# Reordering the router's ranks, the first token gather and the transposes of h in a two-layer mixture-of-experts kernel

## The edit

The two rank products move ahead of the second token tile's `up` product of the shared expert, which is no longer split around them. VectorE counts the windows before it takes the ranks, and normalises the gate weights before it multiplies the shared expert's h. Of the first eight gathered chunks ScalarE takes 0, 1, 2 and 4 and VectorE 3, 5, 6 and 7 (before: the even ones and the odd ones). In each pair h is transposed ahead of the second part of the scatter and signalled by itself; the next pair's selection is transposed after the second gather, behind a wait for ScalarE's copy of h, and is signalled by a new count, `st_full`.

```diff
@@ -188,6 +188,9 @@
 
 
         scratch = ring[:, 2:4, :].rearrange("p a n -> p (a n)")
+
+        FIRST_TAKES = {0: ("xg_even", 1), 1: ("xg_even", 2), 2: ("xg_even", 3), 4: ("xg_even", 4),
+                       3: ("xg_odd", 1), 5: ("xg_odd", 2), 6: ("xg_odd", 3), 7: ("xg_odd", 4)}
 
         def view(at, n):
             return scratch[:, at:at + n]
@@ -353,7 +356,7 @@
 
         L = [dict((n, sem(f"{n}_{l}")) for n in (
...
-        "ht_full", "ht_copied", "st_copied",
...
+        "ht_full", "st_full", "ht_copied", "st_copied",
...
              for l in range(2)]
 
         def value(stage):
@@ -1060,9 +1063,8 @@
                 shared(1, 0, [1])
                 shared(0, 1).then_inc(sh_gate, 1)
                 open_sums()
-                shared(1, 1, [0])
                 ranks()
-                shared(1, 1, [1]).then_inc(sh_gu, 1)
+                shared(1, 1).then_inc(sh_gu, 1)
 
                 pe.wait_ge(rest_ready, NT * (l + 1))
 
@@ -1104,12 +1106,13 @@
                         pe.wait_ge(S["xg_odd"], oct * 4 + 4)
                     else:
 
-                        pe.wait_ge(S["xg_odd"], oct * 4 + 1)
+                        pe.wait_ge(S["xg_even"], oct * 4 + 2)
                     for s, v in slots:
                         pe.wait_ge(S[f"gu_in{s}"], v * 32)
                     for k in range(KD):
                         if piecewise:
-                            pe.wait_ge(S[("xg_even", "xg_odd")[k % 2]], oct * 4 + (k // 2 + 1))
+                            by, nth = FIRST_TAKES[k]
+                            pe.wait_ge(S[by], oct * 4 + nth)
                         if late is not None and k == KD // 2:
                             pe.wait_ge(S[late[0]], late[1])
                         for b, (s, _) in enumerate(slots):
@@ -1167,14 +1170,14 @@
                     gather(3, s_bank[1], 0)
                     pe.wait_ge(S["xg_even"], oct * 4 + 1)
                     gather(4, bank[0], 0)
-                    pe.wait_ge(S["xg_even"], oct * 4 + 2)
+                    pe.wait_ge(S["xg_even"], oct * 4 + 3)
                     gather(5, s_bank[0], 0)
-                    pe.wait_ge(S["xg_odd"], oct * 4 + 2)
+                    pe.wait_ge(S["xg_odd"], oct * 4 + 1)
                     gather(6, s_bank[1], 0)
-                    pe.wait_ge(S["xg_even"], oct * 4 + 3)
+                    pe.wait_ge(S["xg_even"], oct * 4 + 4)
                     gather(7, bank[0], 0)
                     pe.wait_ge(S["selg_ready"], w * PAIRS + 1)
-                    pe.wait_ge(S["xg_odd"], oct * 4 + 3)
+                    pe.wait_ge(S["xg_odd"], oct * 4 + 2)
                     turn_sel(s_bank[0]).then_inc(S["sel0_full"], 1)
 
                     gate_up(oct, slots_of(w, 0), 0, 0, piecewise=True)
@@ -1207,20 +1210,16 @@
                         scatter_strips(0, 1 - half).then_inc(S["strips_done"], 1)
                     if not last:
                         gather_ahead(oct + 1, 2 * j, 1 - buf)
-                        if not (first and j == 0):
-                            pe.wait_ge(S["strips_done"], w * (PAIRS - 1) + (o * 4 + j))
-                            scatter_strips(1, 1 - half)
-                        ins = turn_h(at)
-                    else:
-                        ins = turn_h(at)
+                    turn_h(at).then_inc(S["ht_full"], 1)
+                    if not (first and j == 0):
                         pe.wait_ge(S["strips_done"], w * (PAIRS - 1) + (o * 4 + j))
                         scatter_strips(1, 1 - half)
+                    if not last:
+                        gather_ahead(oct + 1, 2 * j + 1, 1 - buf)
                     if not (last and j == 3):
                         pe.wait_ge(S["selg_ready"], at + 2)
-                        ins = turn_sel(bank[1])
-                    ins.then_inc(S["ht_full"], 1)
-                    if not last:
-                        gather_ahead(oct + 1, 2 * j + 1, 1 - buf)
+                        pe.wait_ge(S["ht_copied"], at + 1)
+                        turn_sel(bank[1]).then_inc(S["st_full"], 1)
                     down(at, slots, half)
 
                 def shared_down():
@@ -1468,14 +1467,15 @@
                     act.wait_ge(S["ht_full"], at + 1)
                     turned(half, 0).then_inc(S["ht_copied"], 1)
                     if not (last and j == 3):
+                        act.wait_ge(S["st_full"], w * (PAIRS - 1) + (o * 4 + j + 1))
                         turned(half, 1).then_inc(S["st_copied"], 1)
                     split_y(at)
 
                 with act.Fori(0, windows) as w:
                     take_xg(w * OCTS, 0, 0, bank[0])
+                    take_xg(w * OCTS, 1, 0, bank[1])
                     take_xg(w * OCTS, 2, 0, s_bank[0])
                     take_xg(w * OCTS, 4, 0, bank[0])
-                    take_xg(w * OCTS, 6, 0, s_bank[1])
                     act.wait_ge(S["sel0_full"], w + 1)
                     turned(1, 1, s_bank[0]).then_inc(S["sel0_copied"], 1)
                     with act.Fori(0, 3) as h:
@@ -1880,16 +1880,19 @@
                 dve.engine_nop().then_inc(picked_ready, 1)
                 w = full((l, "rank"))
                 r2 = w[:, 0:128].rearrange("p (t e) -> p t e", t=NT)
-                link(stt(rank, r2, 1000.0, picked, ALU.add, ALU.mult))
 
                 def count_windows():
 
-                    free(dve.tensor_reduce(nwin_f[:, 0:1], w[:, 128:256], AX.X, ALU.max), (l, "rank"))
-                    copied((l, "rank"))
+                    link(dve.tensor_reduce(nwin_f[:, 0:1], w[:, 128:256], AX.X, ALU.max))
                     link(ts(nwin_f[:, 1:2], nwin_f[:, 0:1], float(SEATS), 1.0, ALU.is_gt, ALU.add))
                     link(stt(nwin_f[:, 2:3], nwin_f[:, 0:1], 2.0 * SEATS, nwin_f[:, 1:2], ALU.is_gt, ALU.add))
                     link(stt(nwin_i[:, :], nwin_f[:, 0:1], 3.0 * SEATS, nwin_f[:, 2:3], ALU.is_gt, ALU.add))
                     dve.engine_nop().then_inc(routed, 1)
+
+                def take_ranks():
+
+                    free(stt(rank, r2, 1000.0, picked, ALU.add, ALU.mult), (l, "rank"))
+                    copied((l, "rank"))
 
                 def make_sel(o, buf):
 
@@ -1931,10 +1934,11 @@
                     multiply(at, half)
                     if not last:
                         take_xg(oct + 1, 2 * j + 1, 1 - buf, bank[0])
+                        dve.wait_ge(S["st_full"], w * (PAIRS - 1) + (o * 4 + j + 1))
                         make_gated(oct + (1 + j // 2), (buf, 1 - buf)[j // 2], o * 4 + (j + 2), (j + 2) % 4)
                     elif j < 2:
 
-                        dve.wait_ge(S["ht_full"], at + 1)
+                        dve.wait_ge(S["st_full"], w * (PAIRS - 1) + (o * 4 + j + 1))
                         make_gated(oct + 1, buf, o * 4 + (j + 2), j + 2)
                     if j == 2 and more:
 
@@ -1958,24 +1962,25 @@
                     make_gated((w + 1) * OCTS + 1, 0, 0, 0)
 
                 count_windows()
+                take_ranks()
                 make_sel(0, 0)
+                link(tt(gate_w, score, picked, ALU.mult))
+                link(dve.tensor_reduce(wsum[:, 0:2], gate_w, AX.X, ALU.add))
+                link(dve.reciprocal(wsum[:, 2:4], wsum[:, 0:2]))
+                for t in range(NT):
+                    link(ts(gate_w[:, t, :], gate_w[:, t, :], wsum[:, 2 + t:3 + t], 2.5, ALU.mult, ALU.mult))
                 dve.wait_ge(sh_silu, l + 1)
                 dve.wait_ge(sh_gu, l + 1)
                 for j in range(2):
                     ins = tt(h_sh[j], s_bank[1][:, j * T:(j + 1) * T], h_sh[j], ALU.mult)
                 ins.then_inc(sh_h, 1)
-                link(tt(gate_w, score, picked, ALU.mult))
-                link(dve.tensor_reduce(wsum[:, 0:2], gate_w, AX.X, ALU.add))
-                link(dve.reciprocal(wsum[:, 2:4], wsum[:, 0:2]))
-                for t in range(NT):
-                    link(ts(gate_w[:, t, :], gate_w[:, t, :], wsum[:, 2 + t:3 + t], 2.5, ALU.mult, ALU.mult))
                 make_gated(1, 0, 0, 0)
                 windows = dve.value_load(nwin_i[0:1, 0:1], min_val=1, max_val=4)
                 with dve.Fori(0, windows) as w:
                     oct = w * OCTS
-                    take_xg(oct, 1, 0, bank[1])
                     take_xg(oct, 3, 0, s_bank[1])
                     take_xg(oct, 5, 0, s_bank[0])
+                    take_xg(oct, 6, 0, s_bank[1])
                     take_xg(oct, 7, 0, bank[0])
                     dve.wait_ge(S["sel0_full"], w + 1)
                     make_gated(oct + 1, 0, 1, 1)
```

(2 more changed lines are left out.)

## What the kernel has to compute

```python
def moe_ffn(x, w_router, router_bias, w_gate, w_up, w_down, ws_gate, ws_up, ws_down):
    # 64 experts, 8 of them for each token, chosen in 4 of 8 groups
    scores = sigmoid(x @ w_router); choice = scores + router_bias
    ...                                   # group mask, then the 8 best experts
    w = scores at the chosen experts; w = w / sum(w) * 2.5
    for each expert e, for its tokens xb:
        y += ((silu(xb @ w_gate[e]) * (xb @ w_up[e])) @ w_down[e]) * w
    shared = (silu(x @ ws_gate) * (x @ ws_up)) @ ws_down
    return routed + shared
x = layer_norm(ALPHA * x + moe_ffn(x), g, b)
```

## Where the time went without the edit

| | before |
|---|---|
| median of 3 runs | 1285.91 us |
| profiled execution, its own time | 1287.45 us |
| its span | 1285.3 us |
| PE busy | 1223.8 us (95%) |
| DVE busy | 383.3 us (30%) |
| ACT busy | 293.9 us (23%) |
| DMA, moved and mean rate | 449.43 MB, 350 GB/s |
| chain that ended last, by engine | PE 72%, DMA 22%, DVE 3%, issue 1%, ACT 1% |
| mean granted clock of TensorE | 0.995 |

### Profiler output for the unedited kernel

One profiled execution on the slowest core, in us unless ns is written; L12 is line 12 of the kernel. 1 busy time (PEld: TensorE's weight loads), 2 busy tenths in 40 slices (PEclk: granted clock), 3 DMA queues, 4 the chain that ended last, 5 costly groups with the idle time before them and its releaser, 6 DMA issues.

```text
span 1285.3 us, 16835 instructions
## 1 busy us (share of the span) xinstructions
PE 1223.8 (95%) x6523; PEld 578.0 (45%) x6526; DVE 383.3 (30%) x860; ACT 293.9 (23%) x731; POOL 23.6 (2%) x37
## 2 busy tenths in 40 slices
PE   8999999999999989998999999999999999989986
PEld 4666663444444333343344547534444443333332
DVE  2675652221212212111233446321212212212114
ACT  0354331221222211121201233221122222212111
POOL 1100000000000000000000000000000000000000
PEclk9999999999999999999999999999999999999998
DMA  9940589999999999999984128799999999999994
GB/s 326 297 140 2 240 285 395 422 421 421 421 420 421 421 421 421 420 421 416 373 311 182 66 75 355 270 420 422 420 422 420 422 420 421 421 422 420 421 414 155
DMA packets 72407, 449.43 MB, mean 350 GB/s; under 512 B 7536, under 2 KB 7664, under 8 KB 25488
## 3 DMA queue, kind: packets, MB, share of 16 engines
q1 hardware_dynamic: 63968, 416.14, 79.1%
q0 software_dynamic: 8368, 32.28, 7.2%
HBM read 447.34 MB, written 1.05 MB: 349 GB/s over the span
## 4 chain that ended last, share of the span: by engine, by line
PE 72%; DMA 22%; DVE 3%; issue 1%; ACT 1%; SPq 0%; DVEq 0%; POOLq 0%
PE bank L1118 28%; DMA ring<-in_l_exp_up_dram 17%; PE bank L1131 11%; PE bank L643 9%; PE bank L987 4%; PE bank L1153 4%; DMA mring<-in_l_exp_up_dram 4%; PE bank L1074 3%; PE bank L1007 2%; PE bank L1097 1%; PE bank L689 1%; PE bank L1232 1%; PE bank L661 1%; PE bank L715 1%; PE bank L676 1%
## 5 line engine op out<-in xcount | busy, mean ns | idle before, releaser
L1118 PE MATMUL bank<-ring,xg 128*64 128x512 f32 x1632 | 453.6, 596 | 18.8 <-DMA ring<-in_l_exp_up_dram 14.3
L1118 PEld LDWEIGHTS bank<-ring,xg 128*64 128x64 f32 x1632 | 154.0, 137 | 247.3 <-issue 238.7
L1131 PE MATMUL bank<-ring,pt_sb 128*64 128x512 f32 x832 | 233.6, 598 | 6.6 <-ACT pt_sb L1453 4.6
L1118 PE MATMUL bank<-mring,xg 128*64 128x512 f32 x384 | 169.2, 593 | 5.0 <-DMA ring<-in_l_exp_up_dram 5.0
L1911 DVE SCALAR_TENSOR_TENSOR mix<-bank,gate_of,mix 128x256 f32<-128x256 f32 x64 | 31.0, 484 | 426.7 <-ACT mix L1446 426.7
L1925 DVE TENSOR_TENSOR yl<-bank,yh 128x512 fp32r<-128x512 f32 x128 | 88.5, 692 | 161.8 <-ACT yh L1459 161.8
L1446 ACT ACTIVATE mix<-bank 128x256 f32<-128x256 f32 x64 | 24.6, 385 | 446.8 <-PE bank L1118 446.8
L1459 ACT ACTIVATE yh<-bank 128x512 fp32r<-128x512 f32 x128 | 76.5, 597 | 186.2 <-PE bank L1131 186.2
L643 PE MATMUL bank<-mring,xT 128*128 128x512 f32 (+1 forms) x288 | 117.1, 562 | 0.0
L1131 PEld LDWEIGHTS bank<-ring,pt_sb 128*64 128x64 f32 x832 | 69.9, 136 | 103.1 <-issue 98.9
L1131 PE MATMUL bank<-down,pt_sb 128*64 128x512 f32 x192 | 87.2, 597 | 3.3 <-ACT pt_sb L1453 3.3
(11 more groups left out here) (239 smaller groups left out, 1002.5 us busy)
## 6 DMA issues: line engine op xcount, KB each, us to landing
ring<-in_l_exp_down_dram SPq DMA_DIRECT2D x104, 1024.0 KB, 19.0
ring<-in_l_exp_gate_dram SPq DMA_DIRECT2D x92, 1024.0 KB, 15.9
ring<-in_l_exp_up_dram SPq DMA_DIRECT2D x92, 1024.0 KB, 20.2
mring<-in_l_exp_gate_dram SPq DMA_DIRECT2D x24, 1024.0 KB, 15.8
mring<-in_l_exp_up_dram SPq DMA_DIRECT2D x24, 1024.0 KB, 19.0
down<-in_l_exp_down_dram SPq DMA_DIRECT2D x24, 1024.0 KB, 19.5
ring<-in_l_exp_gate_dram SPq DMA_DIRECT2D x18, 512.0 KB, 14.5
ring<-in_l_exp_up_dram SPq DMA_DIRECT2D x18, 512.0 KB, 17.4
```

What stands on the lines that cost most here:

```text
L1118: ins = mm(bank[1][b * CAP:(b + 1) * CAP, :], xg[buf][k][:, c:c + CAP], w_k, start=(k == 0), stop=(k == KD - 1))
L1131: ins = mm(s_bank[n][b * CAP:(b + 1) * CAP, :], comb[:, buf, j * P + b * CAP:j * P + (b + 1) * CAP], wd(s)[:, j, n * 512:(n + 1) * 512], s ...
```

## Expected

The weight stream bounds the middle of each expert stage, so time is won only before it is full and after its last wait: 2 x (0.7 + 1.5) = 4.4 us, 1285.9 to 1281.5 us, 8 in 10 between 1279.7 and 1283.6.

## Timing with the edit

Run time stayed within half a per cent, down by 0.25%.

The kernel after the change takes 1282.70 us (median of 10 runs, 1281.55 to 1286.54), the one before 1285.99 us (10 runs, 1284.93 to 1287.07). The ratio is 0.9975, 95% interval 0.9966 to 0.9984: about 3.3 us faster. The profiled execution took 1284.23 us, above its kernel's median, with a span of 1282.4 us against 1285.3 us.

The account below looks back on a forecast made before the run.

Parts of the forecast that it names:

- the start: From first gather to first gate and up product, which releases the weight stream: 5.33 us falls to about 4.6, 0.7 us per layer.
- the end: Last pairs of each layer: the new order hides ScalarE's copy of h, so down starts earlier, 1.5 us per layer.
- The bound: Mid-stage the weight stream bounds, DMA share 1.01 from 540 to 600 us; time saved there turns into waiting for weights.
- I expect little from the earlier ranks, since the gather still follows the shared products: Layer start: shared products' sum is unchanged; a mask wait costs TensorE about 0.1 us, the selection matrix gives about that back.
- The takes give more: Layer start: gate weights formed earlier and chunk 1 on ScalarE free VectorE by about 173.8 us; 0.7 us per layer.
- This holds for two pairs per layer: Layer end: down starts 0.75 us earlier in each of two pairs, 1.5 us per layer; the last pair wins nothing.
- The strongest way to the other side: Wait for the copy of h holds TensorE about 0.5 us in five pairs per layer, 5 us: 1289.5 us; slower 0.03.

## Looking back

### Why the prediction held in sum and missed in its terms

The forecast was 1281.5 us (1279.7 to 1283.6), and 1282.7 us came. The sum was 0.7 us for the start and 1.5 us for the end of each layer; measured, the start is worth 1.60 and 1.35 us, and the end gave nothing (0.97 us longer in layer 0, 0.10 us shorter in layer 1). The two misses offset each other, so that the number was met partly by luck.

**The bound.** That savings in the middle turn into waiting for weights held. From 540 to 600 us the DMA share is 1.01 in both kernels. TensorE's waits for the up matrices in the main ring rose from 19.3 to 29.4 us over the kernel, the waits for ScalarE's copy of h fell from 7.9 us to none, and the stretch from the first gate and up product to the third last pair stayed at 420 us (420.50 and 420.39 before, 420.17 and 419.90 after).

**The start: the right path at half its size.** This is the main cause of the gain: the first gate and up product, which releases the stream of weights, now comes 8.73 us after VectorE's mask of the picked experts instead of 10.33 us (layer 1: 8.74 instead of 10.09). With ranks, gate weights and takes changed and the pairs as before, the kernel took 1282.77 us, as much as with the whole change. The forecast expected almost nothing from forming the ranks earlier, and 0.7 us from the earlier gate weights and the new share of the takes together. The step that failed reads "I expect little from the earlier ranks, since the gather still follows the shared products". With the ranks, the window count and the gate weights moved and nothing else, the first product came 8.76 us after the mask, the whole of the start's gain, and the kernel took 1283.52 us beside 1285.78 us. Two things lie in it. The first, 0.56 us in layer 0 and 0.36 us in layer 1, is what the forecast put at nothing for the ranks: the gather now starts 4.44 us after the mask instead of 5.00 and 4.80. Before, a gap of 0.71 us (0.51 in layer 1) stood ahead of it, in which TensorE's sequencer waited for the window count, loaded it and entered the loop, or waited for the selection matrix; the profile names the matrix, and the runs don't separate the two. This gap is gone, at the price of a wait of 0.15 us for the mask. The second is the stretch from the first gather to the first product, which fell from 5.33 to 4.32 us in that run and to 4.29 us with the whole change, where 4.6 were forecast; this term was too small by 0.3 us. With the gate weights formed earlier VectorE takes its first chunk 6.03 us after the mask in that run, before 7.61 us, and the last gathers no longer wait for its takes (before, 0.84 us).

"The takes give more" missed as well, in that the new share of the takes was not needed for this: that share alone brought the first product 0.6 us nearer to the mask and the kernel to 1284.08 us, and beside the earlier ranks and gate weights it brought 0.03 us in the trace.

**The end: the mechanism right, its worth handed back.** The new order was to let down start 0.75 us earlier in two pairs of each layer, and down did follow the transpose of h by 1.47 us instead of 2.21. The step that failed is "This holds for two pairs per layer": it supposed that nothing waits for weights behind the third last pair, and that TensorE runs at the same pace there. Each failed in one layer. In the kernel before, nothing waited for weights behind the third last pair. After the change layer 0's last gate and up product waited 0.52 us at its start and 1.47 us in its middle, and that pair's down came 15.05 us behind the one before instead of 12.61. In layer 1 nothing waited for the last weights, but the third last pair had waited 3.10 us, TensorE's granted clock fell to 0.50, and its gate and up product took 8.44 us instead of 7.09; these 1.35 us are nearly the whole of what was saved. With the second halves of the last four experts' gate and up weights neither loaded nor waited for, the new order shortened the end by 1.46 us in each layer (40.28 to 38.82 us), which is the forecast's 1.5 us. That shows the size of the saving and, for layer 0, that the waits went with these weights. For layer 1 it shows only that the end is as short when the clock stays up; why it stayed up in that run is open.

What stays open: the new order of the pairs alone gave 1.4 us with an interval from 0 to 2.7 us, of which the end accounts for 0.35 us. Whether it gains something ahead of the full stream is not shown, as the middle stretch varies by 1.6 us from profile to profile, whatever the kernel. What the end loses varies too: with the new order of the pairs and all weights it was 41.25, 40.18, 40.53 and 39.68 us in the four layers that were traced. The same spread of the middle limits what the times of the kernels without the last weights can say: they differ by 4.4 us, where start and end together would give 5.9 us (1.60 + 1.35 + 2 x 1.46).

The strongest way to the other side, a stall of TensorE at the new wait for the copy of h, didn't come: no wait of TensorE for this copy is in the trace, where the kernel before had 7.9 us of them.

### What to carry to other kernels

In a stage bound by a stream, look for what releases the stream: a microsecond there comes back whole (2.95 us in the traces, 3.0 us in the time of the kernel with the pairs left as they were), while one saved on TensorE behind it buys a wait. The end of such a stage is only free of the stream if the last weights have slack; measure when they are needed against when they come before counting a gain there, and look at the granted clock behind each wait. When work of a slow helper engine (here VectorE's gate weights) can be done beside products that TensorE has to do anyway, try that before dividing the copies anew: here the second remedy for the same wait was worth 0.03 us.

### What the runs showed of the hardware

A saved wait can cost twice. TensorE that comes earlier to weights that come when they come is idle for longer, and the clock may fall: behind 3.10 us of idle time (the whole change, layer 1) and behind 2.11 us (only the new order of the pairs, layer 0) the granted clock was at its lower level, and the next gate and up product took 8.44 and 8.78 us instead of 7.09. Behind 2.43 us (only the new order, layer 1) and 2.34 us (the whole change with the last weights left out, layer 1) it stayed at the higher level, so the length of the idle time alone doesn't tell. It is not a matter of the new order alone either: in the kernel before, the clock fell to 0.50 once in the middle of layer 1's stage, from 1143 to 1145 us, in the gate and up product that had waited 2.48 us for weights. No cost of it can be seen: the stretch from the first product to the third last pair was 420.39 us there and 420.50 us in layer 0, where the clock did not fall. In the last three pairs such a stretch is on the path to the end.

A register load and the entry of a loop need not leave a gap on TensorE. With the window count ready 2.4 us ahead of the first gather, and the selection matrix 1.4 us, the gather starts with no gap behind the shared products (before 0.71 and 0.51 us), though the load and the loop's entry lie between them. Which of the two values being late had made the gap isn't shown.
